# Loading a third weight slot behind the output projection, and a tail with interleaved projections and gates

## Time and profile before

| what | value |
|---|---|
| time, median of 3 runs | 957.95 us (956.95 to 959.35) |
| profiled execution, its own time | 957.64 us |
| its span | 955.8 us |
| TensorE matmul busy | 834.3 us (87% of the span) |
| VectorE / ScalarE busy | 333.6 / 170.3 us |
| HBM read / written | 155.41 / 17.90 MB |
| share of the chain that ended last: TensorE | 83% |

### The profile page before, as it was taken

One profiled execution on the slowest core, in us unless ns is written; L12 is line 12 of the kernel. 1 busy time (PEld: TensorE's weight loads), 2 busy tenths in 40 slices (PEclk: granted clock), 3 DMA queues, 4 the chain that ended last, 5 costly groups with the idle time before them and its releaser, 6 DMA issues.

```text
span 955.8 us, 10963 instructions
## 1 busy us (share of the span) xinstructions
PE 834.3 (87%) x4636; PEld 534.2 (56%) x4636; DVE 333.6 (35%) x563; ACT 170.3 (18%) x303; POOL 106.2 (11%) x134
## 2 busy tenths in 40 slices
PE   4999999999989888989999973999787878856996
PEld 3877888788877776568755542333332323323442
DVE  4226666498014341445321254111010101114444
ACT  3214320000023310130001020011111010123244
POOL 0001364100200031200000002011101010000000
PEclk8999999999989979799999985999898999977998
DMA  9230222213420020033649212999999999871001
GB/s 257 72 88 23 67 66 86 70 51 110 111 67 2 3 67 23 28 67 138 223 175 395 88 56 82 421 419 419 421 419 421 421 421 423 329 266 57 1 35 58
DMA packets 69821, 165.99 MB, mean 174 GB/s; under 512 B 7818, under 2 KB 48086, under 8 KB 57349
## 3 DMA queue, kind: packets, MB, share of 16 engines
q1 hardware_dynamic: 63725, 151.52, 42.0%
q0 software_dynamic: 6048, 13.77, 4.7%
HBM read 155.41 MB, written 17.90 MB: 181 GB/s over the span
## 4 chain that ended last, share of the span: by engine, by line
PE 83%; DVE 5%; issue 5%; ACT 4%; DMA 2%; POOL 0%; SPq 0%; POOLq 0%; DVEq 0%; ACTq 0%
PE PB L985 36%; PE PB L1834 14%; PE PQ L1949 6%; PE PQ L1228 6%; PE PQ L1842 6%; PE PB L1827 2%; DMA yd<-arena,idxT 1%; PE PQ L1054 1%; PE PB L1917 1%; PE PQ L1202 1%; PE PB L1173 1%; PE PQ L1234 1%; PE PB L1253 1%; PE PQ L1942 1%; PE PQ L1917 1%
## 5 line engine op out<-in xcount | busy, mean ns | idle before, releaser
L985 PE MATMUL PB<-arena 128*128 128x272 f32 x1472 | 348.1, 398 | 6.7 <-ACT arena L551 1.8
L985 PEld LDWEIGHTS PB<-arena 128*128 128x128 f32 x1472 | 280.9, 193 | 70.9 <-ACT arena L551 3.7
L1834 PE MATMUL PB<-arena 128*64 128x512 f32 x512 | 129.4, 664 | 30.8 <-issue 28.6
L1834 PEld LDWEIGHTS PB<-arena 128*64 128x64 f32 x512 | 44.6, 152 | 104.5 <-issue 104.0
L1738 DVE TENSOR_TENSOR arena<-arena,PB 128x256 f32<-128x256 f32 x16 | 6.7, 421 | 201.4 <-ACT arena L1566 201.4
L1842 PE MATMUL PQ<-arena 128*64 128x512 f32 x256 | 58.4, 598 | 1.1 <-ACT arena L1570 1.1
L1228 PE MATMUL PQ<-arena 128*128 128x512 f32 x128 | 56.2, 595 | 1.6 <-DVE arena L870 1.6
L1949 PE MATMUL PQ<-arena 128*128 128x512 f32 x128 | 56.1, 598 | 0.0
L1949 PEld LDWEIGHTS PQ<-arena 128*128 128x128 f32 x128 | 24.5, 194 | 29.5 <-issue 29.4
L1228 PEld LDWEIGHTS PQ<-arena 128*128 128x128 f32 x128 | 23.9, 190 | 29.8 <-issue 27.7
L1511 POOL DMA_INDIRECT yd<-arena,idxT x16 | 16.0, 1002 | 212.6 <-ACT arena L1577 202.7
(11 more groups left out here) (330 smaller groups left out, 829.5 us busy)
## 6 DMA issues: line engine op xcount, KB each, us to landing
arena<-in_expert_gate SPq DMA_DIRECT2D x16, 2048.0 KB, 29.3
arena<-in_expert_up SPq DMA_DIRECT2D x16, 2048.0 KB, 34.8
arena<-in_expert_down SPq DMA_DIRECT2D x16, 2048.0 KB, 35.2
arena<-in_w_in SPq DMA_DIRECT2D x34, 512.0 KB, 4.1
arena<-in_x_prompt SPq DMA_DIRECT2D x8, 512.0 KB, 11.1
arena<-in_w_out SPq DMA_DIRECT2D x1, 4096.0 KB, 13.8
hd<-arena SPq DMA_DIRECT2D x8, 512.0 KB, 3.6
arena<-in_w_ple_gate SPq DMA_DIRECT2D x1, 4096.0 KB, 15.2
```

What stands on the lines that cost most here:

```text
L985: last = pe.matmul(PB[n % 2][:, h, 0:HT], w, x[:, h * HT:(h + 1) * HT], start=(k == 0), stop=(k == len(ops) - 1))
L1834: last = pe.matmul(bank[2][64 * e:64 * e + 64, :].rearrange("p (q f) -> p q f", q=2), xgT[x][:, k, 64 * e:64 * e + 64], gu, start=(k == 0) ...
```

```diff
-    yg = [behind0([P, 2, D]) for _ in range(2)]
-    sq = behind0([P, NTILE, D])
+    yg = [behind0([P, 2, D]) for _ in range(NTILE)]
+    sq = behind0([P, 2, D])
...
-    xn = [behind2([P, D]) for _ in range(2)]
...
-    routing = arena.room(C_AT, C_AT + SLOT)
+    routing = arena.room(HT2_AT, C_AT)
...
+    def load_gate_half(sp, q):
+        sp.dma_start(WG[:, :, 512 * q:512 * q + 512], a["w_ple_gate"][0].rearrange("(p k) m -> p k m", k=KD)[:, :, 512 * q:512 * q + 512]).then_inc(S["gate_weights_loaded"], 16)
...
-        sp.wait_ge(S["table_ready"], 1)
-        sp.wait_ge(S["plan_ready"], 1)
-        sp.wait_ge(rows_gathered[0], 16)
         load_gate_up(sp, 2, 2, gate_up_loaded[2])
         load_down(sp, 2, 2, down_loaded[2])
...
-        sp.dma_start(WG, a["w_ple_gate"][0].rearrange("(p k) m -> p k m", k=KD)).then_inc(S["gate_weights_loaded"], 16)
+        load_gate_half(sp, 0)
...
-            if n >= 2:
-                sp.wait_ge(S["row_added"], 2 * n - 2)
-            sp.dma_start(yg[n % 2][0:ROWS[n]], yd.rearrange("(i t) d -> t i d", i=2)[n * P:n * P + ROWS[n]]).then_inc(rows_fetched[n % 2], 16)
+            sp.dma_start(yg[n][0:ROWS[n]], yd.rearrange("(i t) d -> t i d", i=2)[n * P:n * P + ROWS[n]]).then_inc(rows_fetched[n], 16)
+            if n == 1:
+                load_gate_half(sp, 1)
...
-        act.wait_ge(rows_stored[0], 16 * (E_PAIRS // 2))
         with act.If(extra > 0):
+            act.wait_ge(rows_stored[0], 16 * (E_PAIRS // 2))
...
+            act.wait_ge(S["rate_ready"], n + 1)
             act.wait_ge(S["gate_ready"], g + 1)
             if g >= 2:
                 act.wait_ge(S["emb_added"], g - 1)
-            A_(sgp[g % 2][0:r], two_halves(bank, g), ACT.Sigmoid).then_inc(S["gate_sigmoid_ready"], 1)
+            A_(sgp[g % 2][0:r], two_halves(bank, g), ACT.Sigmoid, scale=ssq[0:r, n:n + 1]).then_inc(S["gate_sigmoid_ready"], 1)
...
+        for n in range(NTILE):
+            take_embedding(n)
+        for g in range(4):
+            take_projection(g)
+        square_row(0)
+        take_projection(4)
+        for n in range(1, NTILE):
+            square_row(n)
         for n in range(NTILE):
             gate_sigmoid(2 * n)
             gate_sigmoid(2 * n + 1)
-            if n:
-                last_norm(n - 1)
-        last_norm(NTILE - 1)
+            for g in ((5,), (6, 7), (8, 9), (), ())[n]:
+                take_projection(g)
+            last_norm(n)
...
+        def combine(n):
             r = ROWS[n]
-            dve.wait_ge(rows_fetched[n % 2], 16 * (n // 2 + 1))
+            dve.wait_ge(rows_fetched[n], 16)
...
+        def rate(n):
+            r = ROWS[n]
...
-            v.tensor_scalar(xn[n % 2][0:r], X1[0:r, n, :], ssq[0:r, n:n + 1], None, ALU.mult).then_inc(x_normed, 1)
+            v.reciprocal(ssq[0:r, n:n + 1], ssq[0:r, n:n + 1]).then_inc(S["rate_ready"], 1)
...
+        combine(0)
+        take_turned(0)
+        take_turned(1)
+        rate(0)
+        for n in range(1, NTILE):
+            combine(n)
+            rate(n)
+        dve.wait_ge(S["final_gain_loaded"], 16)
         for n in range(NTILE):
             add_embedding(2 * n)
+            if n + 1 < NTILE:
+                take_turned(2 * n + 2)
+                take_turned(2 * n + 3)
             add_embedding(2 * n + 1)
-            if n:
-                last_norm(n - 1)
-        last_norm(NTILE - 1)
+            last_norm(n)
...
-        pe.wait_ge(S["block_taken"], extra + E_PAIRS)
...
+        def project_embedding(g):
             n, q = g // 2, g % 2
-            if g >= 4:
-                pe.wait_ge(S["emb_projection_taken"], g - 3)
+            if g >= 2:
+                pe.wait_ge(S["emb_projection_taken"], g - 1)
             for k in range(2):
                 last = pe.matmul(projected(g), pT[:, k, n * P:n * P + P], wproj[:, k, 512 * q:512 * q + 512], start=(k == 0), stop=(k == 1))
             last.then_inc(S["emb_projected"], 1)
-        pe.wait_ge(S["emb_projection_taken"], 2 * NTILE - 5)
-        for k in range(2):
-            for g in range(2 * NTILE - 2, 2 * NTILE):
...
+        def turn_row(n):
             r = ROWS[n]
-            pe.wait_ge(x_normed, 2 * NTILE + n + 1)
+            pe.wait_ge(S["row_added"], 2 * n + 2)
             for g in (2 * n, 2 * n + 1):
                 if g >= 2:
                     pe.wait_ge(x_turned_taken, 4 * NTILE + g - 1)
                 for k in range(4):
-                    last = pe.transpose(bank[g % 2][:, k * P:k * P + r], xn[n % 2][0:r, 4 * (g % 2) + k:D:KD], ident[0:r, 0:r])
+                    last = pe.transpose(bank[g % 2][:, k * P:k * P + r], X1[0:r, n, 4 * (g % 2) + k:D:KD], ident[0:r, 0:r])
                 last.then_inc(x_turned, 1)
 
-        def gate(n):
-            r = ROWS[n]
+        def gate(g):
+            n = g // 2
             pe.wait_ge(x_turned_taken, 4 * NTILE + 2 * n + 2)
-            if n == NTILE - 1:
-                pe.wait_ge(S["gate_sigmoid_ready"], 2 * n - 3)
-                for k in range(KD):
-                    for q in range(2):
-                        last = pe.matmul(bank[4][NSM * q:NSM * q + NSM, :], hTn[:, k, NPR:T], WG[:, k, 512 * q:512 * q + 512], start=(k == 0), stop=(k == KD - 1))
-                last.then_inc(S["gate_ready"], 2)
-                return
-            for g in (2 * n, 2 * n + 1):
-                if g >= 4:
-                    pe.wait_ge(S["gate_sigmoid_ready"], g - 3)
-                for k in range(KD):
-                    last = pe.matmul(bank[4 + g % 4][0:r, :], hTn[:, k, n * P:n * P + r], WG[:, k, 512 * (g % 2):512 * (g % 2) + 512], start=(k == 0), stop=(k == KD - 1))
-                last.then_inc(S["gate_ready"], 1)
-
-        turn_normed(0)
-        turn_normed(1)
+            if g >= 4:
+                pe.wait_ge(S["gate_sigmoid_ready"], g - 3)
+            for k in range(KD):
+                last = pe.matmul(bank[4 + g % 4], hTn[:, k, n * P:n * P + P], WG[:, k, 512 * (g % 2):512 * (g % 2) + 512], start=(k == 0), stop=(k == KD - 1))
+            last.then_inc(S["gate_ready"], 1)
+
+        def sample_gate():
+            pe.wait_ge(x_turned_taken, 6 * NTILE)
+            pe.wait_ge(S["gate_sigmoid_ready"], 2 * NTILE - 5)
+            for k in range(KD):
+                for q in range(2):
+                    last = pe.matmul(bank[4][NSM * q:NSM * q + NSM, :], hTn[:, k, NPR:T], WG[:, k, 512 * q:512 * q + 512], start=(k == 0), stop=(k == KD - 1))
+            last.then_inc(S["gate_ready"], 2)
+
+        pe.wait_ge(S["emb_taken"], NTILE)
+        for g in range(4):
+            project_embedding(g)
+        turn_row(0)
+        project_embedding(4)
+        pe.wait_ge(S["block_taken"], extra + E_PAIRS)
         pe.wait_ge(S["gate_weights_loaded"], 16)
-        pe.wait_ge(S["block_taken"], E_PAIRS)
-        pe.wait_ge(S["emb_projection_taken"], 2 * NTILE)
         gate(0)
-        turn_normed(2)
-        turn_normed(3)
+        turn_row(1)
+        pe.wait_ge(S["gate_weights_loaded"], 32)
         gate(1)
-        turn_normed(4)
+        project_embedding(5)
         gate(2)
+        turn_row(2)
         gate(3)
+        project_embedding(6)
+        project_embedding(7)
         gate(4)
+        turn_row(3)
+        gate(5)
+        project_sample_embedding()
+        gate(6)
+        turn_row(4)
+        gate(7)
+        sample_gate()
```

More of the change, by code:

```diff
@@ L97 @@
 HT2_AT = HN_AT + NTILE * D
-LG_AT = HT2_AT + 2 * KD * P
 NARENA = C_AT + SLOT
@@ L327, in mixer @@
     hT2 = [arena.at(HT2_AT + KD * P * k, [P, KD, P]) for k in range(2)]
-    Lg = arena.at(LG_AT, [P, NTILE, 36])
+    Lg = shared["logits"][:, :].rearrange("p (n x) -> p n x", n=NTILE)
     cst2, wr, gffn, _, bias = kept
@@ L1418, in experts @@
              "row_marks_ready rows_may_move rows_taken rows_turned sigmoid_ready silu_ready store_indices_copied table_ready "
-             "table_summed x_stored y_ready y_stored tiles_summed").split()
+             "table_summed x_stored y_ready y_stored tiles_summed rate_ready").split()
     S = {n: sem(n) for n in names}
@@ L1427, in experts @@
     rows_stored = [sem(f"rows_stored{k}") for k in range(2)]
-    rows_fetched = [sem(f"rows_fetched{k}") for k in range(2)]
+    rows_fetched = [sem(f"rows_fetched{k}") for k in range(NTILE)]
     def weights_of(name, pair):
@@ L1443, in projected @@
         if n < NTILE - 1:
-            return bank[2 + g % 4][0:ROWS[n], :]
+            return bank[2 + g % 2][0:ROWS[n], :]
         return bank[2][NSM * q:NSM * q + NSM, :]
@@ L1598, in scalar, with square_row @@
                 A_(yb[0][:, 512:1024], bank[5], ACT.Copy).then_inc(S["block_taken"], 1)
[L1600 to L1604, removed]
+        def square_row(n):
+            r = ROWS[n]
             act.wait_ge(S["row_added"], 2 * n + 2)
-            A_(sq[0:ROWS[n], n, :], X1[0:ROWS[n], n, :], ACT.Square, accum_out=ssq[0:ROWS[n], n:n + 1]).then_inc(squares_summed, 1)
+            A_(sq[0:r, n % 2, :], X1[0:r, n, :], ACT.Square, accum_out=ssq[0:r, n:n + 1]).then_inc(squares_summed, 1)
```

(47 more changed lines are left out.)

## The result

The changed kernel takes 947.89 us (median of 9 runs, 945.44 to 954.73) against 958.36 us for the kernel before in the same series (956.95 to 964.19). The ratio is 0.9896, with a 95% interval of 0.9861 to 0.9930: about 10 us less. The two profiled executions agree: spans of 955.8 and 946.1 us, a difference of 9.7.

What follows compares the result with a forecast made beforehand. The prediction took the expert stage to be bound by weight transfers (DMA share 1.01 at 420 GB/s). Its terms, -5.5 - 3 - 20 + 11 + 4 = -13.5 us, gave 944 us, range 937 to 951.

Steps and rivals of the forecast that it cites:

- To the first gate: Tail, between the stores and the first gate product: about 13 us after the stores instead of 33, 20 us less.
- The store beside the gate weights: Tail, last store of expert rows: half the gate weights no longer load beside it, 3 us less.
- The third slot: Routing and start of expert stage: third slot's weights land before the gathers, stream begins at 605.6, about 5.5 us less.
- What is given back: Tail, between the gate products: later projections, a turned row and a stall add about 11 and 4 us.
- added work between the gates: Tail: six later projections and one turned row now stand between gates, about 11 us more.
- stall: Tail: second turned row is taken only after all five rows are added and squared, about 4 us more.
- The way to slower: Tail: TensorE waits on VectorE, its clock halves, two tiles of gate products (14.3 us each) double: 973 us; slower 0.04.

## Why the prediction was right, and which of its terms were not

The forecast was 944 us (937 to 951); the kernel took 947.9, so direction and range held. It claimed 13.5 us, and 10 came: terms that were too large, too small and missing cancelled in part, and that is luck.

**The main cause.** The time falls because the tail's first gate product (the product of a tile's rows with the gate weights) now starts 18.5 us after the last expert product (835.4 to 853.9) instead of 43.5 (836.4 to 879.9). Of these 25 us, 16.3 are lost again behind that point, 14.2 between the first and the last gate product and 2.1 at the end. In the old tail a single wait made 11 of the 43.5 us: ScalarE waited for the stored expert rows, which it didn't need, before it took the embeddings, and ten projections stood behind it. With that wait moved alone, and nothing else changed, the stretch was 32.1 us and nothing was lost behind it, and the kernel took 947.5 us, the same as the whole change (ratio 0.9873, 95% 0.9831 to 0.9914, against 0.9896). So the rest of the new tail gives nothing on top in its present order: what it wins ahead of the first gate it loses behind it.

**To the first gate: right.** The forecast said that the first gate would start 13 us after the stores instead of 33; it was 12.8 and 33.1. But it put those 20 us down to the removed wait, the deferred projections and the short path of the first tile together. It didn't see that the removed wait and the deferred projections remove in part the same time: with the wait put back into the changed kernel, the first gate started 19.2 us after the last expert product, and the tail (from that product to the end) was only 1.3 us longer.

**The store beside the gate weights: too small.** 3 us were forecast for the half of the gate weights that no longer loads beside the last store. That store took 3.75 us instead of 8.4 (838.45 to 846.8), 4.7 less, and with the gate weights loaded in one piece again the tail was 5.4 us longer (the kernel 3 us by the ratios of time). The stores go by GpSimd's queue and the weights by SyncE's. The Trainium skill, DMA: Bandwidth & Descriptors, section "Issuing engines are not separate DMA queues", says that transfers of any engine run on the same 16 DMA engines and interleave; the traces agree, with 10.2 us for the last store beside 4 MB and 3.75 us beside 2 MB.

**The third slot: too large.** For asking for the third slot's weights early, 5.5 us were forecast, and 1 to 2 came: with this alone the ratio was 0.9975 (0.9948 to 1.0001), and the expert stage, from the first gate and up product to the last down product, was 1.7 us shorter in the changed kernel than before. The mechanism was seen (the first refill starts when the first slot comes free, at 605.6 us in both traces), but the size was not: the sum took the old third load to end near 611 us and the refill to win all of that. In the changed kernel's trace the transfer engines' share was 0.26 between 583 and 605.6 us (0.65 before), and 0.70 from there to 610 (1.00 before). The lead over the kernel before, added up from the windows' rates, was 6.0 MB at 583 us and 1.5 MB at 610 us, 3.6 us at 420 GB/s. Of these 1.7 us show in the length of the expert stage; what took the other 2 was not isolated. (Both kernels load embeddings, projection weights and the final gain, 2.1 MB, beside the last pair's weights.)

**What is given back: right in sum, wrong in parts.** 11 us of added work between the gates and 4 us of stall were forecast, +15; the stretch from the first to the last gate product grew by 14.2. The added work was only 6.6 us: with the stall taken away by another order on VectorE, the stretch was 73.1 us against 66.5 before. The forecast counted six projections there, but the fifth of the ten runs ahead of the first gate, and the sample's two take 1.84 us together. The stall was 4.8 us, near the forecast 4, since VectorE adds and rates all five tiles and multiplies the first embedding product before it takes the second tile's turned halves. What the sum left out is what follows: after that idle time the granted clock was 0.73 in the next 9.7 us, and the gate product took 9.67 us instead of 6.87, 2.8 us more. This made up for the work that was counted too high, so the sum agrees by luck. Taking the second tile's halves after the third tile's addition removed stall and slow product together, and the kernel took 938.3 us (ratio 0.9796).

**The way to slower.** The forecast named TensorE waiting on VectorE and its clock at half over two tiles' gate products, 28.6 us. The wait and the lower clock did happen, but over part of one gate product instead of four, and so cost 2.8 us.

**The end: not in the forecast.** From the last gate product to the end it takes 11.5 us instead of 9.4. The two table loads of the last section are the reading of the trace for it, and no run tested it.

## What to carry to other kernels

Before a stage is rearranged, look for a wait on the chain whose instruction doesn't use what it waits for: moving one such wait brought as much here as a rewrite of the tail. When several edits shorten the same stretch, their gains don't add; each should be timed alone and taken out alone. And an in-order engine that does all of one step for every tile before the first of the next holds up whoever needs the second tile, with the idle time and then with the clock that follows it; a buffer filled early is worth only what the transfers behind it gain: here 6 MB fetched 25 us earlier gave 1 to 2 us.

## What the runs showed of the hardware

Where the changed kernel's sigmoid has one more wait, the table load ahead of it starts later. ScalarE changes between the tables of sigmoid and square root in each tile. In the kernel before, the load for the last sigmoid ran 3.8 us before its products were ready (timeline, start and us first):

```profile
942.55 1.28 ACT L1615 ACT_TABLE_LOAD   x1
...
946.39 1.20 ACT L1615 ACTIVATE arena<-PQ 32x512 f32<-32x512 f32 x2 [2.55 <-PE PQ L1942]
```

In the changed kernel, whose sigmoid also waits for the tile's rate, the load starts only when the products are done:

```profile
934.72 1.28 ACT L1611 ACT_TABLE_LOAD   x1 [2.08 <-issue]
936.01 1.38 ACT L1611 ACTIVATE arena<-PQ,keep 32x512 f32<-32x512 f32 x2
...
940.50 0.18 ACT L1616 ACTIVATION_READ_ACCUMULATOR arena<-arena 32x1 f32 x1
940.70 1.28 ACT L1618 ACT_TABLE_LOAD   x1
```

In the kernel before, none of the loads for the sigmoid waited and the sigmoid behind it did; in the changed kernel four of five loads waited. The trace doesn't name what they waited for: that the added wait put the wait for the products on the load is a reading of the times (products done at 934.64, load at 934.72) and not shown. So 1.28 us that used to be hidden stand in the open. So does the load for the last square root, since the last tile's norm now stands alone at the end: in the kernel before a load ran at that place from 948.64 to 949.92, almost all of it beside VectorE's additions, which ended at 949.72; now VectorE has nothing to add between 940.70 and 941.98. No run took that wait away, so its share in the 2.1 us by which the end grew is not shown by an experiment. The Trainium skill, ScalarE: Activation LUTs, section "What ACT_TABLE_LOAD costs", gives 1283 ns for a load and a drain of about 1380 ns with each switch. The load agrees; the drain is not to be seen here: the load starts 0.02 us after the accumulator is read (940.68 to 940.70), and the next instruction 0.02 us after the load (941.98 to 942.00).

The granted clock fell after a short wait of TensorE: after 4.8 us of idle time ahead of the third gate it was 0.73 over the next 9.7 us, a mix of the two levels, 1.2 and 2.4 GHz, where it had been 1.00 in the 14.7 us of the first two gates. With the second tile's halves taken earlier, so that there was no gap, it was 1.00 over the whole 73.1 us of the gates.
